# Two decoder blocks in one kernel: the last two down steps of each feed-forward layer taken together, by pieces of two result tiles

**Profiler page.** How to read it: one execution, slowest core, us unless ns; L and a number is a source line. 1 busy time by engine, 2 the same in 40 slices (tenths; PEclk the granted TensorE clock), 3 DMA queues, 4 the chain that set the end, 5 groups by cost and what they waited for, 6 DMA issues and landing times.

```text
span 968.3 us, 19332 instructions
## 1 busy us (share of the span) xinstructions
PE 950.9 (98%) x7838; PEld 916.0 (95%) x7838; DVE 712.5 (74%) x1135; ACT 489.1 (51%) x717; POOL 86.9 (9%) x132
## 2 busy tenths in 40 slices
PE   8999999999999999899999999999999999999998
PEld 8999999999999987599999999989999999999998
DVE  5896877777759878968777777698876676565654
ACT  6344644433447557846444433537667555334441
POOL 7000000000000042410000000020000000000000
PEclk9999999999999999999999999999999999999999
DMA  8756848686845662048586868435344357564621
GB/s 271 265 174 222 300 159 293 230 287 195 289 153 171 229 218 88 1 141 294 161 295 231 291 208 282 139 120 181 97 170 155 108 173 260 178 215 134 232 68 44
DMA packets 129836, 186.99 MB, mean 193 GB/s; under 512 B 6384, under 2 KB 100976, under 8 KB 129776
## 3 DMA queue, kind: packets, MB, share of 16 engines
q1 hardware_dynamic: 122000, 159.69, 49.7%
q0 software_dynamic: 6912, 25.17, 7.3%
q10 hardware_dynamic: 864, 1.29, 0.4%
HBM read 185.09 MB, written 1.05 MB: 192 GB/s over the span
## 4 chain that ended last, share of the span: by engine, by line
PE 84%; DVE 7%; DMA 3%; ACT 3%; issue 2%; SPq 1%; DVEq 0%; ACTq 0%
PE ps L1907 42%; PE ps L1985 19%; PE ps L1903 12%; PE ps L1905 4%; DMA g_raw<-in_a_w_in 2%; DVE g_lo L1186 1%; ACT g_hi L679 1%; PE ps L2115 1%; DMA g_raw<-in_w_up 1%; PE ps L2062 1%; PE ps L2180 1%; DVE rstd L1242 1%; DVE ybuf L1206 1%; PE ps L2195 1%; DVE ada_acc L1264 1%
## 5 line engine op out<-in xcount | busy, mean ns | idle before, releaser
L1907 PE MATMUL ps<-opa_hi,g_hi 128*128 128x256 f32 x864 | 230.0, 287 | 2.8 <-ACT opa_hi L728 1.1
L1907 PE MATMUL ps<-opa_lo,g_hi 128*128 128x256 f32 x864 | 220.7, 283 | 0.0
L1907 PE MATMUL ps<-opa_hi,g_lo 128*128 128x256 f32 x864 | 182.7, 284 | 0.0
L1304 DVE TENSOR_TENSOR g_lo<-g_raw,g_hi 128x2048 fp32r<-128x2048 f32 x54 | 123.8, 2292 | 69.7 <-ACT g_hi L753 69.7
L1907 PEld LDWEIGHTS ps<-opa_hi,g_hi 128*128 128x128 f32 x864 | 166.5, 193 | 6.3 <-issue 3.9
L1907 PEld LDWEIGHTS ps<-opa_lo,g_hi 128*128 128x128 f32 x864 | 162.4, 192 | 0.1
L1985 PE MATMUL ps<-hid_hi,d_hi 128*128 128x256 f32 x528 | 147.8, 280 | 1.8 <-DVE hid_lo L1307 1.7
L1985 PE MATMUL ps<-hid_hi,d_lo 128*128 128x256 f32 x528 | 147.4, 279 | 0.0
L1985 PE MATMUL ps<-hid_lo,d_hi 128*128 128x256 f32 x528 | 147.3, 279 | 0.0
L1186 DVE TENSOR_TENSOR g_lo<-g_raw,g_hi 128x2048 fp32r<-128x2048 f32 x54 | 123.5, 2289 | 32.1 <-ACT g_hi L679 28.7
L1907 PEld LDWEIGHTS ps<-opa_hi,g_lo 128*128 128x128 f32 x864 | 139.8, 193 | 0.0
(11 more groups left out here) (339 smaller groups left out, 1805.2 us busy)
## 6 DMA issues: line engine op xcount, KB each, us to landing
g_raw<-in_f_w_gu SPq DMA_DIRECT2D x44, 1024.0 KB, 8.7
ada_raw<-in_w_ada POOLq DMA_DIRECT2D x48, 512.0 KB, 6.4
d_raw<-in_f_w_down SPq DMA_DIRECT2D x22, 1024.0 KB, 5.2
g_raw<-in_w_in SPq DMA_DIRECT2D x14, 1024.0 KB, 8.9
g_raw<-in_w_gate SPq DMA_DIRECT2D x11, 1024.0 KB, 7.3
g_raw<-in_w_up SPq DMA_DIRECT2D x11, 1024.0 KB, 9.8
d_raw<-in_w_down SPq DMA_DIRECT2D x11, 1024.0 KB, 5.1
g_raw<-in_a_w_in SPq DMA_DIRECT2D x8, 1024.0 KB, 7.5
```

Source lines behind the costliest of these rows:

```text
L1304: dve.tensor_tensor(part_view(g_lo, g0 + r, True), raw_cols(c % 2, r % 2, True), part_view(g_hi, g0 + r, True).bitcast(F32), ALU.subtract) ...
L1907: mm = pe.matmul(pair(b)[:, a, :], wt[:, a * P:(a + 1) * P], xt, **st)
```

**Timings so far.**

| What | Value |
|---|---|
| time, median of 3 runs | 968.98 us (967.33 to 969.05) |
| profiled execution, its own time | 969.98 us |
| span in the profile | 968.3 us |
| granted TensorE clock, mean | 0.996 of full speed |
| PE busy | 950.9 us, 98% of the span |
| DVE (VectorE) busy | 712.5 us, 74% |
| ACT (ScalarE) busy | 489.1 us, 51% |
| chain that ended last, by engine | PE 84%, DVE 7%, DMA 3%, ACT 3%, issue 2% |
| down steps (L1985) in that chain | 19% |

**Computes.**

```python
def swiglu(h, w_gu, w_down):
    g, u = jnp.split(h @ w_gu, 2, axis=-1)
    return (jax.nn.silu(g) * u) @ w_down

def swiglu_2(h, w_gate, w_up, w_down):
    return (jax.nn.silu(h @ w_gate) * (h @ w_up)) @ w_down
...
        h = h + swiglu(rms_norm(h, f_norm[layer]), f_w_gu[layer], f_w_down[layer])
...
    x = x + gt_f[:, None, :] * swiglu_2(h, w_gate[l], w_up[l], w_down[l])
```

**Modification.** The down steps 20 and 21 of each of the three feed-forward layers are no longer taken one after the other. The eight result tiles are taken in four pieces of two. TensorE waits for the operands of step 20 and takes its pieces 0 and 1; then it waits for the operands of step 21; then it takes piece 0 and piece 1 of step 21, step 20 and step 21 of piece 2, and step 20 and step 21 of piece 3. The number of matmuls and their operands stay the same. `tail_done` goes out after the step-21 products of pieces 0, 1 and 2, and `d_done` rises by 2 at the end instead of by 1 after each step. No other engine's program is changed.

```diff
@@ -1985,9 +1985,20 @@
                         mm = pe.matmul(pair(a // 2)[:, a % 2, :], w[:, r % 2, a * P:(a + 1) * P], x[:, r % 2, :],
                                        start=(s == 0 and a % 2 == 0 and n == 0), stop=(s == FT - 1 and n == 2),
                                        skip_group_check=True)
-                    if s == FT - 1 and a in (1, 3, 5):
-                        mm.then_inc(tail_done, 1)
                 mm.then_inc(d_done, 1)
+
+            def last_ready(r):
+                pe.wait_ge(d_hi_made, d0 + 20 + r + 1)
+                pe.wait_ge(d_lo_made, d0 + 20 + r + 1)
+                pe.wait_ge(hid_lo_made, d0 + 20 + r + 1)
+
+            def last_part(r, piece):
+
+                for a in (2 * piece, 2 * piece + 1):
+                    for n, (w, x) in enumerate(((d_hi, hid_hi), (d_hi, hid_lo), (d_lo, hid_hi))):
+                        mm = pe.matmul(pair(piece)[:, a % 2, :], w[:, r, a * P:(a + 1) * P], x[:, r, :],
+                                       start=False, stop=(r == 1 and n == 2), skip_group_check=True)
+                return mm
 
             def both(i, r, s):
 
@@ -2007,8 +2018,17 @@
             with pe.Fori(1, 5) as i:
                 for r in range(4):
                     both(i, r, None)
-            d_step(5, 0, 20)
-            d_step(5, 1, 21)
+            last_ready(0)
+            last_part(0, 0)
+            last_part(0, 1)
+            last_ready(1)
+            for piece in range(4):
+                if piece >= 2:
+                    last_part(0, piece)
+                mm = last_part(1, piece)
+                if piece < 3:
+                    mm.then_inc(tail_done, 1)
+            mm.then_inc(d_done, 2)
 
         pe.wait_ge(consts, c_basic)
         unread(16)
```

**Estimate beforehand.** The prediction took TensorE, busy 98% of the span, to bound the kernel at all three places. It summed 1.4 + 1.4 + 1.1 = 3.9 us, to 972.8 us, range 970.7 to 976.0.

**Effect.** The kernel needs nearly the same time, 0.17% more.

The changed kernel takes 970.70 us (median of 14 executions, 969.33 to 971.68) where the kernel before, on the same chip, takes 969.01 us (14 executions, 966.78 to 969.88): 1.69 us or 0.17% slower, ratio 1.0017 with a 95% interval of 1.001 to 1.0024. It became slower, as forecast, but by less than half of the 3.8 us forecast.

The account below looks back on a forecast made before the run.

Parts of the forecast that it names:

- The standstill: At the wait for step 21 after half of step 20: about 1.4 us more of idle TensorE.
- The second layer: Down steps' end in the second layer: TensorE goes on at once, so 1.4 us charged.
- The first layer: Down steps' end in the first layer: TensorE goes on at once, so 1.4 us charged.
- counter-case: Attention behind first layer absorbs its 1.4 us, existing dip moves away (1.7 us back): 969.8 us; same 0.14, faster 0.04.
- The end: Third layer: VectorE's last pair of additions starts at about 965.4, so the end moves by some 1.1 us.
- The clock: Possible extra on top: each new idle time might bring one dip of the granted clock, costing 1.7 us.

**Why the prediction was right in direction and too large in size.**

**Main cause.** The change made the kernel slower, by 1.7 us (970.70 against 969.01), because TensorE now comes to its wait for the operands of step 21, the last of the 22 down steps of a feed-forward layer, when only half of step 20's products are behind it, and stands there 1.4 us in each of the three feed-forward layers. Step 21's hidden tile and weights share two buffers with step 19; ScalarE and VectorE begin them when step 19 is done and need about as long as one whole step 20 (958.61 to 961.23 in the third layer, where the 24 products of a step take 2.80 us). Shown from both sides: with those operands made earlier in buffers of their own, the same new order took 966.1 us where the kernel before took 968.8 (ratio 0.9974, 0.9965 to 0.9984), and no standstill was left in the trace; the same buffers with the old order took 968.5 us against 968.9 (ratio 0.9996, 0.9985 to 1.0007). Among executions at a mean granted clock of 0.998 the buffers alone took 967.9 us, 1.1 below the kernel before, and with the new order 966.1. With the wait the order costs 1.7 us (2.1 to 2.2 among executions at a mean clock of 0.998 and 1.000, 1.4 at 0.996); without it, it gains about 1.8: 1.1 us in the first layer and 0.7 at the end, by the traces.

**The standstill: right.** The prediction read from starts in the timeline that half a step is 1.40 us and that this would become idle time. Measured: 1.41 to 1.42 us in each layer. The rule behind it is in the Trainium skill, "TensorE: Matmul & The Clock Gate", section "Step-by-step: what each phase is for": matmuls stay in program order, and only weight loads are pulled ahead. This trace agrees: the second half of step 20, whose operands the first half had been using since 958.36 us, waits with everything else until 961.34.

**The second layer: right.** 1.4 us were charged, as TensorE goes straight on to the norm behind it. Between the first step-21 product and the norm's first product it was 3.04 us before and 4.44 us after.

**The first layer: the step that failed.** The prediction took TensorE to bound the kernel here as it does in the second layer, the only one whose hand-over it had rows of, and charged the full 1.4 us because TensorE goes straight on to the next product. It does, but the key/value product there does not set its own pace: VectorE's chain (residual additions, low parts, norm) does. Before, the chain of waits leaves TensorE after six of step 21's products and runs through VectorE alone, to the transposes some 22 us later, where TensorE had waited 0.96 us for it (start us, us, what):

```profile
289.40 0.95 PE ps L1985 x6
...
290.38 0.69 DVE xres L1351
...
301.43 2.29 DVE g_lo L1186
...
311.20 0.44 PE ps L2086 x2
```

In the changed kernel pieces 0 and 1 (the first four of the eight result tiles) come out as early as before, counted from step 21's first product, and pieces 2 and 3 just when VectorE gets to them, so its additions did not move: the first starts 0.98 us behind that product in both. TensorE's later start was taken out of the wait at the transposes (0.20 us is left of it) and out of a stall of 0.1 us in the product itself. The 0.5 us left of 1.4 at the transposes came by another way: ScalarE makes the high part of the next weights (g_hi) behind that product, at 300.14 instead of 298.68, and VectorE waits 0.52 us for it. The chain of waits of the changed kernel goes there:

```profile
289.57 4.44 PE ps L1999 x36
294.01 5.77 PE ps L1907 x48
...
300.14 1.93 ACT g_hi L679
...
302.09 2.29 DVE g_lo L1186
...
311.90 0.44 PE ps L2106 x2
```

From the first step-21 product of the first layer to that of the second it was 337.16 us before (289.40 to 626.56) and 337.53 us after (289.57 to 627.10), each with one half-clock stretch between: 0.4 us net. A second trace of the changed kernel has 337.25 us, the one with the new order in the first layer alone 337.51, and the one with the old order there and the new one in the second layer 336.84; the means are 0.4 us apart, with 0.3 us between traces of the same order. TensorE's busy share of 98% had not shown VectorE's chain, but the list of its waits of before had that 1.0 us row ("DVE gu"). The prediction named the absorption as its counter-case and left it out of the sum.

**The end: 0.6 us, not 1.1.** VectorE's last addition did end later by the amount forecast: from the first step-21 product of the third layer it is 4.20 us to it before (960.91 to 965.11) and 5.36 us after (961.34 to 966.70). But the program ends with the last store. Before, the stores went out close together; spread out, the last ones land sooner after their issue. The stores of the result, before and then changed (issues: engine, count, KB each, median us from issue to landing):

```profile
out_x<-xres SPq DMA_DIRECT2D x3, 256.0 KB, 2.4
out_x<-xres ACTq DMA_DIRECT2D x1, 128.0 KB, 2.7
out_x<-xres SPq DMA_DIRECT2D x1, 128.0 KB, 2.7
```

```profile
out_x<-xres SPq DMA_DIRECT2D x3, 256.0 KB, 2.8
out_x<-xres ACTq DMA_DIRECT2D x1, 128.0 KB, 2.0
out_x<-xres SPq DMA_DIRECT2D x1, 128.0 KB, 2.2
```

From the first step-21 product to the end of the span: 7.34 us before (960.91 to 968.25), 7.95 us after (961.34 to 969.29). In all eight traces the last two stores take 2.6 to 2.7 us where VectorE's additions end in one block and 2.0 to 2.2 us where they end in three. That the store's gain comes from this spacing is read from these rows and was not tried by itself.

**The sum.** 0.4 + 1.4 + 0.6 = 2.4 us in the traces where the prediction's sum was 3.9 us: 1.0 us too much in the first layer, 0.5 at the end. Executions at the same mean granted clock come near it: 969.4 against 967.2 us at 1.000 and 971.0 against 968.9 at 0.998.

**The clock: what stays open.** The medians differ by 1.7 us and not by 2.2 because fewer of the changed kernel's executions were at the lowest mean clock: 2 of 25 at 0.996, against 18 of 67 before (at 1.000 it was 8 of 25 against 16 of 67). The prediction feared that each new standstill would bring a stretch at half the clock, at 1.7 us: in two traces with three standstills of 1.4 us each, none did. Such a stretch behind the second layer's norm, where the kernel before had it too, costs about 1.5 us (7.49 us for 48 products with it, 5.98 without). I then thought that the later norm avoids it; a run with the new order in that layer alone still had it, and so had the second trace of the changed kernel. With the new order in the first or the second layer alone, 12 of 24 executions were at 0.996. Whether the change makes the stretches rarer, or the counts differ by chance, the runs do not settle.

**What to carry to other kernels.**

When products of two steps are interleaved on an in-order engine, the wait for the second step moves ahead of work that needs no wait; ask first whether the second step's operands are there by then, and if two buffers tie them to an earlier step, add the buffer before changing the order. A delay of the busiest engine is worth its full length only where no one else's chain has it waiting a few microseconds later, so read its own list of waits, and the chain of waits, behind each place of the change before adding the delay up. For a difference of 0.2%, compare executions at the same granted clock: two sets of the very same kernel, 12 and 35 executions, had medians 0.8 us apart.

**What the runs showed of the hardware that I had not expected.**

A half-clock stretch belongs to an execution, not to a program: of one and the same kernel, one trace had a stretch at 0.50 behind the second layer's norm (48 products in 7.49 us) and another had none (5.99 us, mean clock 1.000). Standing still for 1.4 us between dense products did not bring one on in any of the eight places where the traces have such a standstill: three in each of two traces of the changed kernel, and one in each of the two with the new order in a single layer.
